# Strassen's weight sums made once a layer: kept in a DRAM scratch between the two halves of a layer

**Profiler page.** One profiled execution on the slowest core, in us unless ns is written; L12 is line 12 of the kernel. 1 busy time (PEld: TensorE's weight loads), 2 busy tenths in 40 slices (PEclk: granted clock), 3 DMA queues, 4 the chain that ended last, 5 costly groups with the idle time before them and its releaser, 6 DMA issues.

```text
span 1873.6 us, 31223 instructions; the slowest of 8 cores (1871.4 to 1873.6 us)
## 1 busy us (share of the span) xinstructions
PE 1854.4 (99%) x9116; PEld 870.3 (46%) x9116; DVE 1556.1 (83%) x2257; ACT 840.5 (45%) x1680; POOL 77.4 (4%) x150
## 2 busy tenths in 40 slices
PE   8999999999999999999999999999999999999998
PEld 4444444444444444444444444444444444444446
DVE  5799869976999869999768986799689997799975
ACT  5644466433444325444255533655154442444432
POOL 0000000000000000000000000000000000000000
PEclk9999999999999999999999999999999999999999
DMA  9753633544444444455544363453444454455572
GB/s 180 183 91 69 112 68 69 90 91 89 82 86 85 88 78 84 88 90 91 96 76 77 71 107 72 68 90 69 88 76 85 91 91 83 75 108 100 107 137 91
DMA packets 38496, 172.01 MB, mean 92 GB/s; under 512 B 2880, under 2 KB 19392, under 8 KB 19904
## 3 DMA queue, kind: packets, MB, share of 16 engines
q0 software_dynamic: 21024, 151.00, 45.9%
q1 hardware_dynamic: 17312, 19.03, 3.2%
HBM read 312.63 MB, written 8.39 MB: 171 GB/s over the span
## 4 chain that ended last, share of the span: by engine, by line
PE 95%; DVE 1%; DMA 1%; ACT 1%; issue 1%; DVEq 0%; ACTq 0%; POOLq 0%
PE bank L638 41%; PE bank L570 20%; PE bank L707 18%; PE bank L505 8%; PE bank L700 3%; PE bank L742 2%; PE bank L562 2%; DMA wslot<-wt 1%; PE bank L425 1%; PE bank L735 0%; PE bank L447 0%; ACT y_sb L794 0%; ACT conv L791 0%; DVE x_sb L1097 0%; DVE y_sb L1158 0%
## 5 line engine op out<-in xcount | busy, mean ns | idle before, releaser
L638 PE MATMUL bank<-side 128*128 128x512 bf16 x1536 | 373.3, 379 | 0.0
L707 PE MATMUL bank<-y_sb,wslot 128*128 128x512 bf16 x1376 | 298.8, 379 | 0.0
L638 PE MATMUL bank<-hT,wslot 128*128 128x512 bf16 x1024 | 262.8, 379 | 0.0
L638 PEld LDWEIGHTS bank<-side 128*128 128x128 bf16 x1536 | 150.0, 98 | 181.3 <-issue 1.0
L707 PEld LDWEIGHTS bank<-y_sb,wslot 128*128 128x128 bf16 x1376 | 134.6, 98 | 162.4 <-issue 0.3
L966 ACT ACTIVATE gx<-bank 128x512 f32<-128x512 f32 x128 | 76.6, 598 | 292.3 <-PE bank L638 292.3
L783 ACT ACTIVATE sq<-x_sb 128x512 f32<-128x512 f32 (+1 forms) x126 | 77.5, 618 | 284.8 <-DVE x_sb L1338 256.2
L570 PE MATMUL bank<-side 128*128 128x512 bf16 x768 | 182.7, 379 | 0.0
L638 PEld LDWEIGHTS bank<-hT,wslot 128*128 128x128 bf16 x1024 | 99.9, 98 | 120.9 <-issue 1.0
L1338 DVE TENSOR_TENSOR x_sb<-bank,x_sb 128x512 f32<-128x512 f32 x112 | 77.3, 690 | 87.8 <-PE bank L707 69.7
L1396 POOL DMA_DIRECT2D wslot<-wt x134 | 70.7, 528 | 1618.6 <-PE bank L638 716.7
(11 more groups left out here) (139 smaller groups left out, 2756.8 us busy)
## 6 DMA issues: line engine op xcount, KB each, us to landing
wslot<-wt POOLq DMA_DIRECT2D x134, 1024.0 KB, 9.2
x_sb<-x SPq DMA_DIRECT2D x8, 1024.0 KB, 17.9
gx<-wt POOLq DMA_DIRECT2D x7, 1024.0 KB, 10.1
out<-x_sb SPq DMA_DIRECT2D x9, 512.0 KB, 12.5
out<-x_sb SPq DMA_DIRECT2D x14, 256.0 KB, 2.7
wslot<-wt POOLq DMA_DIRECT2D x4, 512.0 KB, 10.1
wsb_sb<-wsb SPq DMA_DIRECT2D x2, 1024.0 KB, 11.1
side<-wt POOLq DMA_DIRECT2D x1, 1024.0 KB, 17.7
```

The source lines that it names most:

```text
L638: i = e.matmul(banks[b][:, :], lhsT=left[:, u, k, :], rhs=right[:, k, :], start=(fresh and k == 0), stop=(k == 3), skip_group_check=True)
L707: i = e.matmul(banks[b][:, :], lhsT=W[:, dd, c, :], rhs=y_sb[:, c, tb * TB:(tb + 1) * TB], start=(c == 0), stop=(c == KI - 1))
```

**Starting point.**

- median of 3 runs: 1876.22 us (1875.11 to 2005.3)
- the profiled execution: 1875.16 us
- its span, slowest core (core 1): 1873.6 us
- spans of the 8 cores: 1871.4 to 1873.6 us
- granted TensorE clock, mean: 0.997 to 0.999
- TensorE busy: 1854.4 us, 99%
- VectorE busy: 1556.1 us, 83%
- ScalarE busy: 840.5 us, 45%
- DMA queue of POOL: 151.00 MB, 45.9% of 16 engines
- DMA queue of SP: 19.03 MB, 3.2% of 16 engines

**Computes.**

```python
def mixer_a(h, w_in, v_norm_g, w_s, b_s, w_out):      # layers 0, 2
    u, v, z = jnp.split(h @ w_in, 3, axis=-1)
    v = rmsnorm(v, v_norm_g)
    vc = v.reshape(b, s // CHUNK, CHUNK, A_GROUPS, D_INNER // A_GROUPS)
    mixed = jnp.einsum("gts,bnsgc->bntgc", tril(w_s), vc) + bias
    return (u * mixed * jax.nn.silu(z)) @ w_out

def mixer_b(h, w_in, w_conv, w_out):                  # layers 1, 3
    bg, cg, xs, z = jnp.split(h @ w_in, 4, axis=-1)
    conv = causal_conv3(cg * xs, w_conv)
    return (bg * conv * jax.nn.silu(z)) @ w_out

for i in range(4):
    x = x + mixer(i)(rmsnorm(x, norm_g[i]))
return rmsnorm(x, final_g)
```

**Patch.** A DRAM tensor `sums` of 112 rows of 128x2048 bf16 is added. In a first half SP stores each region of sums to its row once `wsum_vec` says that its two sums (for a v pair, its one sum) are made. In the second half of the same layer SP loads the rows into the same regions, when the last product on the region's former sums is done, and TensorE waits for the load (`wait_sum`) in place of `wsum_vec`; VectorE makes no sums there. The exception is the v pair 0 of layer 0, which has no sums in stage 0. VectorE, in the stages in which it makes sums, first waits until every earlier store of that region has landed (`region_stored`). The weight tiles whose sums are kept come without the quarter A21, which only the sums read: "b" and "uz" tiles in two DMAs of a half and a quarter, the odd v tile as its second half. SP's program walks all stages in order, after the x loads; the load of the second mixing matrices comes after stage 1's sums, and the first output stores stand between the loads of stage 7.

```diff
+def kept(s, *tile):
+    l, p = STAGES[s]
+    return p == 1 and not (l == 0 and tile[:2] == ("v", 0))
+def sum_regions(*tile):
+    return range(4) if tile[0] == "v" else range(2 * (tile[1] % 2), 2 * (tile[1] % 2) + 2)
+def sum_release(s, *tile):
+    if tile[0] == "v":
+        return [(s, part, "v", tile[1], 3) for part in ("e", "b1", "b2", "c")]
+    if tile[0] == "uz":
+        return [(s, "b2", "u", tile[1]), (s, "c", "u", tile[1])]
+    return [(s, "b1", 1, tile[1]), (s, "c", 1, tile[1])]
+def sum_tiles(s):
+    if is_a(s):
+        return [("v", nq) for nq in range(0 if s else 1, 2)] + [("uz", g) for g in range(8)]
+    return [("b", j) for j in range(KI)]
...
+    sums_d = nc.dram_tensor("sums", [N_ROWS, 128, 2048], BF16, kind="Internal").ap()
...
+            def wait_sum(*name):
+                if name in N.sum_in:
+                    r, m = N.sum_in[name]
+                    e.wait_ge(sum_in[r], m)
+                else:
+                    e.wait_ge(wsum_vec, N.wsum[name])
...
-                            e.wait_ge(wsum_vec, N.wsum[s, "b", j, 0])
+                            wait_sum(s, "b", j, 0)
...
+            def region_stored(sx, kind, n, i):
+                regions = sum_regions(kind, n)
+                m = N.store[sx, kind, n, regions[i * len(regions) // 4]]
+                if m:
+                    e.wait_ge(sum_stored[regions[i * len(regions) // 4]], m)
+
             def weight_sum(sx, j, i):
+                if kept(sx, "b", j):
+                    return
+                region_stored(sx, "b", j, i)
...
+                if kept(*name) and name[1] == "b":
+                    e.dma_start(out=wbuf[slot][:, 0:2048], in_=wt_d[row][:, 0:2048]).then_inc(w_in[slot][0], 16)
+                    e.dma_start(out=wbuf[slot][:, 3072:4096], in_=wt_d[row][:, 3072:4096]).then_inc(w_in[slot][0], 16)
+                    return
...
             for q in range(4, NPC):
                 input_x(q)
-            e.wait_ge(y_done, N.last_y[1])
-            e.dma_start(out=wsb[:, :], in_=wsb_d[1]).then_inc(wsb_in, 16)
...
+            tenant = {}
+            for s, (l, p) in enumerate(STAGES):
+                for i, tile in enumerate(sum_tiles(s)):
+                    regions = sum_regions(*tile)
+                    for h, r in enumerate(regions):
+                        row = sums_d[sum_row(s, *tile) + h]
+                        if kept(s, *tile):
+                            if r in tenant:
+                                b, m = N.psum[tenant[r]]
+                                e.wait_ge(full[b], m)
+                            e.wait_ge(sum_stored[r], N.store[(s - 1,) + tile + (r,)] + 16)
+                            e.dma_start(out=side[:, 2048 * r:2048 * r + 2048], in_=row).then_inc(sum_in[r], 16)
+                        elif p == 0:
+                            e.wait_ge(wsum_vec, N.wsum[(s,) + tile + ((h + 1) * 4 // len(regions) - 1,)])
+                            e.dma_start(out=row, in_=side[:, 2048 * r:2048 * r + 2048]).then_inc(sum_stored[r], 16)
+                        tenant[r] = sum_release(s, *tile)[h]
+                    if s == LAST and i >= 6 and (i - 6) % 4 == 0 and i < 15:
+                        q = (i - 6) // 4
+                        e.wait_ge(out_done, 4 * q + 4)
+                        stores += output_y((q // 2) * TB, TB, 4 * (q % 2), 4 * (q % 2) + 4)
+                if s == 1:
+                    e.wait_ge(y_done, N.last_y[1])
+                    e.dma_start(out=wsb[:, :], in_=wsb_d[1]).then_inc(wsb_in, 16)
+            e.wait_ge(out_done, 16)
+            stores += output_y(TB, TB, 4, 8)
```

More of the change, by code:

```diff
@@ L80, in scaled_rows, with sum_row @@
     return range(3 * (b - 5), min(3 * (b - 4), 2 * KD)) if b >= 5 else range(0)
+def kept(s, *tile):
+    l, p = STAGES[s]
+    return p == 1 and not (l == 0 and tile[:2] == ("v", 0))
+def sum_row(s, *tile):
+    l = STAGES[s][0]
+    base = sum(24 if i % 2 == 0 else 32 for i in range(l))
+    if tile[0] == "v":
+        return base + 4 * tile[1]
+    return base + (8 if tile[0] == "uz" else 0) + 2 * tile[1]
+def sum_regions(*tile):
+    return range(4) if tile[0] == "v" else range(2 * (tile[1] % 2), 2 * (tile[1] % 2) + 2)
+def sum_release(s, *tile):
+    if tile[0] == "v":
+        return [(s, part, "v", tile[1], 3) for part in ("e", "b1", "b2", "c")]
[6 more added lines that the diff above has]
+    return [("b", j) for j in range(KI)]
+N_ROWS = 112
 def layer_base(l):
@@ L100, in __init__ @@
         self.wsum = {}
+        self.sum_in = {}
+        self.region_loads = [0] * 4
+        self.stores = [0] * 4
+        self.store = {}
         self.square = {}
@@ L124, in load @@
         for h in range(2 if name in ((0, "v", 0), (0, "v", 1)) else 1):
-            self.half[slot][h] += 16
+            self.half[slot][h] += 32 if name[1] in ("b", "uz") and kept(*name) else 16
         self.tile[name] = (slot, self.half[slot][0], self.half[slot][1])
@@ L131, in weight_sums @@
     def weight_sums(self, *tile):
+        s, kind, n = tile
+        regions = sum_regions(kind, n)
+        if kept(s, kind, n):
+            for r in regions:
+                self.region_loads[r] += 16
+            for i in range(4):
+                r = regions[i * len(regions) // 4]
+                self.sum_in[tile + (i,)] = (r, self.region_loads[r])
+            return
         for i in range(4):
             self.wsum[tile + (i,)] = len(self.wsum) + 1
+        for r in regions:
+            self.store[tile + (r,)] = self.stores[r]
+            if STAGES[s][1] == 0:
+                self.stores[r] += 16
     def norm(self, s, g0, k, last=False):
@@ L341, in build_program @@
         wsum_vec = sem("wsum_vec")
+        sum_in = [sem(f"sum_in{r}") for r in range(4)]
+        sum_stored = [sem(f"sum_stored{r}") for r in range(4)]
         tap1_done = sem("tap1_done")
@@ L526, in m7 @@
                             wait_emptied((s, "b1", "v", nq, tc))
[L527 removed]
+                            wait_sum(s, "v", nq, 2)
                             product("b2", tc, hsum[2], vsum[2], False)
                         def m3(tc):
[L531 removed]
+                            wait_sum(s, "v", nq, 3)
                             product("c", tc, hq[1][1], vsum[3], False)
@@ L659, in m7 @@
                             wait_emptied((s, "b1", u, j))
-                            e.wait_ge(wsum_vec, N.wsum[s, "b", j, 2])
+                            wait_sum(s, "b", j, 2)
                             product("b2", u, S[:, 2], hsum[2], False)
                         def m3(u):
-                            e.wait_ge(wsum_vec, N.wsum[s, "b", j, 3])
+                            wait_sum(s, "b", j, 3)
                             product("c", u, S[:, 3], hq[1][1], False)
@@ L1032, in v_weight_sum @@
             def v_weight_sum(sx, nq, i):
+                if kept(sx, "v", nq):
+                    return
+                region_stored(sx, "v", nq, i)
                 slot, m, _ = N.tile[sx, "v", 2 * nq]
@@ L1052, in uz_weight_sum @@
             def uz_weight_sum(sx, g, i):
+                if kept(sx, "uz", g):
+                    return
+                region_stored(sx, "uz", g, i)
                 slot, m, _ = N.tile[sx, "uz", g]
@@ L1394, in load @@
                 held[slot] = name
+                if kept(*name) and name[1] == "b":
+                    e.dma_start(out=wbuf[slot][:, 0:2048], in_=wt_d[row][:, 0:2048]).then_inc(w_in[slot][0], 16)
+                    e.dma_start(out=wbuf[slot][:, 3072:4096], in_=wt_d[row][:, 3072:4096]).then_inc(w_in[slot][0], 16)
+                    return
+                if kept(*name) and name[1] == "uz":
+                    A = wbuf[slot].rearrange("p (a m k c) -> p a m k c", a=2, m=2, k=KD)
+                    A_d = wt_d[row].rearrange("p (a m k c) -> p a m k c", a=2, m=2, k=KD)
+                    e.dma_start(out=A[:, 0], in_=A_d[:, 0]).then_inc(w_in[slot][0], 16)
+                    e.dma_start(out=A[:, 1, :, 4:8], in_=A_d[:, 1, :, 4:8]).then_inc(w_in[slot][0], 16)
+                    return
+                if kept(name[0], "v", name[2] // 2) and name[1] == "v" and name[2] % 2:
+                    e.dma_start(out=wbuf[slot][:, 2048:4096], in_=wt_d[row][:, 2048:4096]).then_inc(w_in[slot][0], 16)
+                    return
                 if name not in ((0, "v", 0), (0, "v", 1)):
```

14 lines of the change are left out of this document (7 added, 7 removed).

**Estimate beforehand.** The prediction took TensorE, busy 1854.4 of 1873.6 us, to bound the kernel. The profiled 1875.16 us, less 0 for the relief, plus 8.8 for the stall, gave 1884.0 us, put at 1884.5 us; range 1875 to 1893 us.

**Outcome.** Slower: a run takes 0.52% more time than it did.

The changed kernel takes 1885.67 us in the median, the kernel before 1875.61 us in the same set of runs. The ratio is 1.0052 with an interval of 1.0041 to 1.0062, from which disturbed executions are left out. It is 10 us slower, 0.5%, inside the 2%. The profiled execution has a span of 1884.6 us on its slowest core, core 2.

The account below looks back on a forecast made before the run.

Parts of the forecast that it names:

- The relief is worth nothing: Second halves: dropping sums takes some 146 us, about 9%, off VectorE's work; the time returned was taken as 0.
- The stall in stage 0: Stage 0, first "uz" sum: VectorE waits for a store behind the x loads until 80.2 us, 9.0 us late.
- What reaches the end: From stage 0 to the kernel's end: 9.0 - 0.2 = 8.8 us reach TensorE, and nothing later gives them back.
- The other cores: Stage 0: core 0 has its x by about 72.9 us and would lose about 5 us; the slowest core counts.
- The steady part: Steady tiles: added stores and loads of sums stay covered, DMA engines at 9.2 of 12.09 us in first halves; no cost.
- Rival 3: First halves: the sums' traffic displaces weight loads, up to 1.3 us per tile, 62 us in all, 1946 us; chance 0.05.
- The price of a transfer by a page: Stage 0's 512 KB store: 2.0 us plus bytes over 436 GB/s, 3.2 us instead of 3.8 us, sum 0.6 us less.

**Why the prediction was right, and where it missed.**

- **The relief is worth nothing.** Held, to within 2.8 us: TensorE has no wait in stage 3 before and after, and the run without sums gains 1.1 us, which its interval can't tell from none. The relief is 119.8 us of VectorE's busy time, not 146: the working multiplied single durations of 682 ns, and back to back the sums overlap (79.90 and 80.51 us are 0.61 us apart). In the windows of stage 3 four sums are worth 11.09 - 8.88 = 2.21 us.
- **The stall in stage 0.** Held in its place and its cause, and nearly in its size on VectorE: on the slowest core, core 2, the first "uz" sum starts at 79.90 us where 80.2 us was worked out, after a wait of 8.72 us, not 9.0. On core 1, whose rows the working used, it is 79.42 us and 8.18 us. Both runs in which no store of pair 1's sums stands behind the x loads lose nothing.
- **What reaches the end.** Missed in size. The working passed VectorE's loss on, 8.8 us in all (it names 0.4 us as lost on the way and subtracts 0.2; with the clock held up, 0.1 was measured). The medians are 10.06 us apart. The term that was left out is TensorE's clock: it falls in the gap, and the next products take about twice as long. With matmuls in the gap `m_group` is 1.5 us earlier. That 8.8 comes so near to 10.06 is in part luck: on core 1 the wait was put 0.8 us too high, and the clock's 1.6 us there was not in the sum. The trace before had a hint of the clock: behind the wait of 2.7 us in the head, 16 matmuls of 256 columns (L425) take 3.32 us on core 1, at a clock of 0.50 from 14 to 16 us, and 16 others at 19.21 us take 1.91 us.
- **The other cores.** Missed in size: core 0 was put at a loss of about 5 us from the end of its x data before the change. Its VectorE waits 7.1 us, and its span grows from 1871.9 to 1880.1 us. The store was not late: by the working it lands at 72.9 + 1.6 + 2.2 = 76.7 us, and the sum starts at 76.48 us. The start of the wait was wrong: the working took core 1's 71.19 us for every core, and core 0 reaches this sum at 69.42 us before the change and at 69.38 us after it.
- **The steady part.** Held for this kernel: no wait of TensorE for a load of sums, in stages 1 and 5 neither, no wait of VectorE for a store but the one in stage 0; loads land after 4.8 us, stores after 3.7 us (medians). The engine time of a first half was put at 9.2 of 12.09 us, 0.76; the windows show 0.79 in the changed kernel.
- **Rival 3** did not come about, and its mechanism was not the one that decides. Pushed over the edge by doubled stores, what is late is the store into a region that VectorE must overwrite, at a median of 14.1 us, while weights land after 13.5 us of the 16.4 us they have. The price of a store in engine time, 1.6 us in the working, is 1.8 us beside weights.
- **The price of a transfer by a page** (the Trainium skill, "DMA: Bandwidth & Descriptors", section "Anatomy of one DMA — SWDGE (gpsimd) path") gave an estimate of 3.2 us for a store of 512 KB; the stores' median of 3.7 us lies between that and the 3.8 us of the working. The delay that the Trainium skill warns of there for targets in HBM does not show in these medians: stores land sooner than loads, 3.7 against 4.8 us, though the two run in different stages.

**What to carry to other kernels.**

Taking 120 us of work off an engine that was 92% busy but not late returned nothing here; look for the wait that the work causes before pricing the work. What replaces it brings waits of its own, and here their price was set by what was already queued where the new transfers are issued: one stretch in 1.9 ms, in which 4 MB stood ahead of a 512 KB store, made the whole difference, and the order of issue undid it. A wait has two ends, and both differ from core to core: read when the data lands and when it is needed on the same core. When a gap opens in front of TensorE, count the lower clock behind the gap too.

**What the runs showed of the hardware.**

The granted clock fell to 0.50 in or behind gaps of TensorE that are short against the kernel: 7.5 us in the changed kernel, and 3.1 us in the run with two x loads ahead, where the products behind the gap took 1.87 to 1.91 us in place of 1.03. In that run it fell to 0.51 behind a gap of 2.3 us on core 7, and stayed at 1.00 behind one of 2.0 us on core 5. The 0.8 us gap at `m_group` in stage 0 left it at 1.00. A 512 KB store landed 11.5 us after its issue behind four x loads, 20.8 us after an earlier issue behind two, and 3.7 us after it in the median of the changed kernel. The median of 4.0 us in the run with the x loads behind became 14.1 us once the stores of three stages were doubled, while the loads of sums, in stages without such stores, went from 4.3 to 4.5 us.
